# Order of the split-operand matmuls: column block outside, the three passes inside

## The chip, the cores and the metric

The kernel runs on one core of a Trainium2 chip. The metric is the device time of one launch in microseconds (us), the median over several runs. Inputs and weights lie in HBM, as do the outputs; the layout of the weights into slabs is prepared before the launch.

## The reference

One inference step of a two-layer decoder trunk, for 1024 prompt tokens and for 8 sequences of 4 new tokens each (1056 token columns in all), with a model width of 1024. Layer 0 mixes tokens with a multi-scale retention of 4 heads, layer 1 with a sliding-window attention of 16 query heads and 4 key heads. Each layer ends in a feed-forward block of width 4096:

```python
hp = rms_norm(xp, norm_mix[i])
op, sp = retention(hp, s0, pos_p, ret_w_in[r], ret_w_out[r])      # layer 0
op, k1, v1 = swa_prompt(hp, pos_p, swa_w_qkv[a], ...)             # layer 1
xp = xp + op
a = relu(rms_norm(xp, norm_ffn[i]) @ w_up);  xp = xp + (a * a) @ w_down
```

All of it is float32, and nearly all of the arithmetic is the projections: activations of 1056 rows times weight matrices with 1024 or 4096 rows.

## The kernel before, in words

Activations are kept transposed, features on the 128 partitions and the 1056 tokens along the free axis. A projection is done in output tiles of 128 features, and its inner dimension in steps of 128. A weight slab holds four such steps for one output tile (128 x 512 values).

To reach float32 accuracy with float32r matmuls, every operand of a projection is held as two float32r parts: a high part (`whi` for weights, `hhi` or `ahi` for activations) and the remainder (`wlo`, `hlo` or `alo`). ScalarE makes `whi` by a cast (lines 659 and 774), VectorE makes `wlo` by a subtraction (lines 1003 and 1272). A product is then three passes: `whi` times high, `whi` times low, `wlo` times high, all summed into the same place of PSUM.

Two functions on TensorE issue these passes.

- `passes` (line 1687) does one step of 128 in the inner dimension, for all 1056 tokens. They are cut into `NTB = 3` column blocks of `TB = 352`, and each block has a PSUM bank of its own: banks 0 to 2 for even output tiles `m`, banks 3 to 5 for odd ones. It issues nine matmuls (line 1692): the loop over the three passes is outside, that over the three blocks inside. Its callers are `product` (one output tile: `n_slabs` slabs of four steps), `products`, `first_products` and, in `attention_out`, `slab`.
- `half_product` (line 1947) is used in the feed-forward chunks from the second on, where four blocks of a product are replaced by sums and differences so that fewer multiplications are needed. It works on 528 tokens, as two column blocks of `QT = 264` in two banks, and takes four steps of the inner dimension. Per step it issues six matmuls (line 1953), passes outside, blocks inside.

Each matmul instruction brings its own load of the stationary operand, a 128x128 weight tile.

What sets the order: TensorE runs its program as it is written. Ahead of a slab it waits for `w_lo` (the slab has been split), at the start of an output tile for `mt_free` (VectorE has read the bank set out), and where the activations have just been made for `h_lo` or `a_lo`. There is no wait inside `passes` or `half_product`. The last matmul of a slab increments `slab_used`; on that semaphore wait ScalarE's splits of a later slab into the same ring slot, and VectorE's read-out of the finished bank set, one instruction for three banks (`add_x`, line 1041; `read_normed`, line 1036).

Between the projections of the retention layer stand the chunk steps (line 1823). They hold products with split operands of their own: line 1845 issues six matmuls of 512 columns that go to banks 0 and 1 in turn, and lines 1851 to 1853 issue three of 512 columns that add into one bank.

Of the kernel before, what the change touches and what calls it, by code (L numbers as in the profile page):

```python
# [32 lines left out]
TB, NTB = 352, 3  # L33
# [77 lines left out]
def trunk(nc, xT, weights, tables, attn_tables, consts, ret_masks, ret_decays, attn_consts,  # L111
          state_in, cache_k, cache_v, yT, state_p, kp_out, vp_out, state_s, ks_out, vs_out):
    with ExitStack() as ctx:
        base = (nc.sbuf_base + 31) // 32 * 32

        def at(name, offset, shape, dt):
            return nc.alloc_sbuf_tensor_at(name, shape, dt, offset=base + offset)
# [22 lines left out]
        whi = at("whi", o_whi, [P, RING, 512], F32R)  # L140
        wlo = at("wlo", o_wlo, [P, RING, 512], F32R)
# [1544 lines left out]
        def _(pe):  # L1686
            def passes(m, slot, s, k, hi, lo, first, last):

                w = slice(k * P, (k + 1) * P)
                for j, (a, b) in enumerate(((whi, hi), (whi, lo), (wlo, hi))):  # L1690
                    for t in range(NTB):
                        mm = pe.matmul(ps[:, 3 * (m % 2) + t, 0:TB], a[:, slot, w],  # L1692
                                       b[:, s * KG + k, t * TB:(t + 1) * TB],
                                       start=(first and j == 0), stop=(last and j == 2))
                return mm

            def product(m, mt, quad, i0, n_slabs, hi, lo, k_ready=None, between=None, more=0, within=None):

                for s in range(n_slabs):
                    i = i0 + s  # L1700
                    pe.wait_ge(w_lo, quad * 4 + (i + 1 + more))
                    if s == 0 and not (isinstance(mt, int) and mt < 2):
                        pe.wait_ge(mt_free, mt - 1)
                    for k in range(KG):
                        if k_ready is not None:
                            pe.wait_ge(k_ready[0], k_ready[1] + (s * KG + k + 1))
                        mm = passes(m, i % RING, s, k, hi, lo, s == 0 and k == 0, s == n_slabs - 1 and k == KG - 1)
                        if within is not None and s == 1 and k == 1:
                            within()
                    mm.then_inc(slab_used, 1)  # L1710
                    if between is not None:
                        between(s)

            def products(m, mt, quad, i0, a0, ahi=ahi, alo=alo, more=0):


                for j in range(2):
                    pe.wait_ge(w_lo, quad * 4 + (i0 + j + 1 + more))
                    pe.wait_ge(mt_free, mt + (j - 1))
                    for k in range(KG - 1):  # L1720
                        if j == 0:
                            pe.wait_ge(a_lo, a0 + (k + 1))
                        passes(m + j, (i0 + j) % RING, 0, k, ahi, alo, k == 0, False)
                pe.wait_ge(a_lo, a0 + KG)
                for j in range(2):
                    passes(m + j, (i0 + j) % RING, 0, KG - 1, ahi, alo, False, True).then_inc(slab_used, 1)
                for j in range(2, DT):
                    product(m + j, mt + j, quad, i0 + j, 1, ahi, alo, more=more)
# [218 lines left out]
            def half_product(e, pair, hi, lo, adds=False):  # L1947

                for k in range(KG):
                    w = slice(k * P, (k + 1) * P)  # L1950
                    for a, b in ((whi, hi), (whi, lo), (wlo, hi)):
                        for t in range(2):
                            mm = pe.matmul(ps[:, 2 * pair + t, 0:QT], a[:, e % RING, w],  # L1953
                                           b[:, k, t * QT:(t + 1) * QT],
                                           start=(not adds and k == 0 and b is hi and a is whi),
                                           stop=(k == KG - 1 and a is wlo), skip_group_check=adds)
                mm.then_inc(slab_used, 1)

            def ffn(c, f, mt0):
# [16 lines left out]
                for q in range(2):  # L1976
                    e = 7 * q
                    part(e)
                    if q:
                        pe.wait_ge(r_done, block_count(c, f, 0, 0) + 1)  # L1980
                    else:
                        pe.wait_ge(mt_free, mt - 1)
                    half_product(e, 0, *quarter(0, 0))
                    part(e + 1)
                    pe.wait_ge(mt_free, mt + 2 * q)
                    pe.wait_ge(formed, FORMS * f + 28)
                    half_product(e + 1, 2, *t1)
                    part(e + 2)
                    if q:
                        pe.wait_ge(c_read, read(0, 4))  # L1990
                    half_product(e + 2, 1, *t2)
                    part(e + 3)
                    pe.wait_ge(p1_kept, c * 2 + (14 * f - 2 + q + 1))
                    half_product(e + 3, 0, *quarter(1, 0), True)
                    part(e + 4)
                    if q:
                        pe.wait_ge(c_read, read(0, 2))
                    pe.wait_ge(formed, FORMS * (f + 1))
                    half_product(e + 4, 3, *t3)
                    part(e + 5)  # L2000
                    pe.wait_ge(c_read, read(q, 1))
                    half_product(e + 5, 1, *quarter(0, 1))
                    part(e + 6)
                    pe.wait_ge(c_read, read(q, 3))
                    half_product(e + 6, 2, *quarter(1, 1), True)
# [416 lines left out]
```

## Time and profile before

| what | value |
|---|---|
| median of 3 runs | 2820.53 us (2818.31 to 2820.87) |
| profiled execution, its own time | 2821.41 us |
| profiled execution, span of the instructions | 2819.6 us |
| mean granted TensorE clock | 0.996 of full speed |
| PE (matmuls) busy | 2781.0 us, 18344 instructions |
| PEld (weight loads) busy | 2658.4 us, 18344 instructions |
| DVE / ACT / POOL busy | 1534.3 / 802.8 / 146.9 us |

How to read it: PE is TensorE's matmul stream and PEld the loads of stationary operands, which run beside it. A matmul's record lasts from its start until its last result is written, so the records of successive matmuls overlap, and the time that one costs in a row of many is the distance between starts, not the mean duration. DVE is VectorE, ACT ScalarE, POOL GpSimd.

### The profile page before, as it was taken

How to read it: one execution, taken by the hardware profiler on the slowest of the kernel's cores; microseconds unless marked ns; L12 is line 12 of the kernel's file. 1: busy time of each engine (PE TensorE's matmuls, PEld its weight loads, DVE VectorE, ACT ScalarE, POOL GpSimd, SP SyncE). 2: the span in 40 equal slices, each digit the busy share in tenths (PEclk: the TensorE clock that was granted, in tenths of full speed). 3: DMA queues.
4: the chain of work that ended last, by engine and by line, in shares of the span. 5: the costliest groups of instructions: out<-in, count | busy, mean ns of one | idle time of the engine just before them, and what ended most of it. 6: DMA issues, size and time to landing. Idle time of an engine off the chain costs nothing.

```text
span 2819.6 us, 45099 instructions
## 1 busy us (share of the span) xinstructions
PE 2781.0 (99%) x18344; PEld 2658.4 (94%) x18344; DVE 1534.3 (54%) x2136; ACT 802.8 (28%) x1462; POOL 146.9 (5%) x114
## 2 busy tenths in 40 slices
PE   8999999999999999999999999999999999999999
PEld 8889969978996999999999999986899999999999
DVE  6543554454345577445554466457557654455544
ACT  3231132123113333223322242136323322233221
POOL 0000000000000110000000012124320000000000
PEclk9999999999999999999999999999999999999999
DMA  3232142122214111112111122230011111121112
GB/s 136 75 112 62 31 150 64 47 86 90 62 42 141 42 45 46 41 45 60 52 44 38 45 64 81 65 98 16 23 45 42 49 46 41 45 60 48 45 41 91
DMA packets 91237, 173.18 MB, mean 61 GB/s; under 512 B 9936, under 2 KB 15312, under 8 KB 90448
## 3 DMA queue, kind: packets, MB, share of 16 engines
q1 hardware_dynamic: 89200, 166.10, 18.6%
q10 hardware_dynamic: 1920, 5.41, 0.9%
q8 instruction: 87, 1.43, 0.2%
q14 instruction: 30, 0.25, 0.0%
HBM read 142.54 MB, written 25.56 MB: 60 GB/s over the span
## 4 chain that ended last, share of the span: by engine, by line
PE 93%; DVE 4%; DMA 1%; ACT 1%; issue 1%; POOL 0%; SPq 0%; DVEq 0%; ACTq 0%; POOLq 0%
PE ps L1692 61%; PE ps L1953 20%; PE ps L1832 2%; PE ps L1845 1%; PE ps L1734 1%; PE ps L2192 1%; PE ps L2165 1%; PE ps L2176 1%; DVE wlo L1003 1%; DMA s<-in_state_in 1%; PE ps L1820 1%; PE ps L1874 1%; PE ps L1787 1%; PE ps L1805 0%; DVE x L1041 0%
## 5 line engine op out<-in xcount | busy, mean ns | idle before, releaser
L1041 DVE TENSOR_TENSOR x<-ps,x 128x1056 f32<-128x1056 f32 x168 | 211.0, 1256 | 511.0 <-PE ps L1692 510.9
L1692 PE MATMUL ps<-ahi,whi 128*128 128x352 f32 x1920 | 414.9, 324 | 3.4 <-DVE x L1041 3.4
L1692 PE MATMUL ps<-alo,whi 128*128 128x352 f32 x1920 | 415.4, 324 | 0.0
L1692 PE MATMUL ps<-ahi,wlo 128*128 128x352 f32 x1920 | 412.1, 323 | 0.0
L1692 PE MATMUL ps<-hhi,whi 128*128 128x352 f32 x1824 | 400.4, 328 | 10.3 <-DVE hlo L1011 8.6
L1692 PE MATMUL ps<-hlo,whi 128*128 128x352 f32 x1824 | 396.4, 326 | 0.0
L1692 PE MATMUL ps<-hhi,wlo 128*128 128x352 f32 x1824 | 392.7, 324 | 0.0
L774 ACT CAST whi<-wraw 128x512 fp32r<-128x512 f32 x252 | 156.0, 619 | 628.7 <-PE ps L1692 440.0
L1692 PEld LDWEIGHTS ps<-ahi,whi 128*128 128x128 f32 x1920 | 325.3, 188 | 5.8 <-issue 5.7
L1692 PEld LDWEIGHTS ps<-ahi,wlo 128*128 128x128 f32 x1920 | 328.0, 189 | 0.0
L1692 PEld LDWEIGHTS ps<-alo,whi 128*128 128x128 f32 x1920 | 326.6, 188 | 0.0
L1692 PEld LDWEIGHTS ps<-hhi,whi 128*128 128x128 f32 x1824 | 309.3, 189 | 11.7 <-DVE hlo L1011 8.6
L1692 PEld LDWEIGHTS ps<-hhi,wlo 128*128 128x128 f32 x1824 | 312.7, 189 | 0.0
L1692 PEld LDWEIGHTS ps<-hlo,whi 128*128 128x128 f32 x1824 | 312.4, 189 | 0.0
L1003 DVE TENSOR_TENSOR wlo<-wraw,whi 128x512 fp32r<-128x512 f32 x200 | 169.1, 861 | 194.8 <-ACT whi L659 194.2
L659 ACT CAST whi<-wraw 128x512 fp32r<-128x512 f32 x200 | 122.3, 617 | 406.8 <-PE ps L1692 399.5
L1272 DVE TENSOR_TENSOR wlo<-wraw,whi 128x512 fp32r<-128x512 f32 x252 | 179.1, 711 | 56.1 <-ACT whi L774 56.1
L1953 PE MATMUL ps<-hhi,wlo 128*128 128x264 f32 x896 | 183.2, 286 | 0.0
L1953 PE MATMUL ps<-hlo,whi 128*128 128x264 f32 x896 | 182.7, 285 | 0.0
L1953 PE MATMUL ps<-hhi,whi 128*128 128x264 f32 x896 | 182.0, 284 | 0.0
L1953 PEld LDWEIGHTS ps<-hhi,whi 128*128 128x128 f32 x896 | 140.6, 189 | 0.0
L1953 PEld LDWEIGHTS ps<-hhi,wlo 128*128 128x128 f32 x896 | 139.3, 188 | 0.0
(224 smaller groups left out, 3398.0 us busy)
## 6 DMA issues: line engine op xcount, KB each, us to landing
wraw<-in_weights SPq DMA_DIRECT2D x424, 256.0 KB, 2.6
s<-in_state_in SPq DMA_DIRECT2D x32, 512.0 KB, 4.1
out_state_s<-s SPq DMA_DIRECT2D x32, 512.0 KB, 4.1
zr<-z_a ACTq DMA_DIRECT2D x40, 132.0 KB, 2.4
x<-in_xT SPq DMA_DIRECT2D x8, 528.0 KB, 8.0
rope_tab<-in_tables SPq DMA_DIRECT2D x4, 1056.0 KB, 5.3
out_yT<-x SPq DMA_DIRECT2D x8, 528.0 KB, 2.7
out_state_p<-s_ret SPq DMA_DIRECT2D x4, 512.0 KB, 4.1
```

The lines of the kernel that those rows point to most:

```text
L659: act.copy(whi[:, i % RING, :], wraw[:, i % RING, :]).then_inc(w_hi, 1)
L774: act.copy(whi[:, e % RING, :], part_source(e)).then_inc(w_hi, 1)
L1003: dve.tensor_tensor(wlo[:, i % RING, :], wraw[:, i % RING, :], f32(whi[:, i % RING, :]), ALU.subtract).then_inc(w_lo, 1)
L1041: dve.tensor_tensor(blocks(x[:, k, :]), bank_set(m), blocks(x[:, k, :]), ALU.add).then_inc(mt_free, 1)
L1272: dve.tensor_tensor(wlo[:, e % RING, :], part_source(e), f32(whi[:, e % RING, :]), ALU.subtract).then_inc(w_lo, 1)
L1692: mm = pe.matmul(ps[:, 3 * (m % 2) + t, 0:TB], a[:, slot, w], b[:, s * KG + k, t * TB:(t + 1) * TB], start=(first and j == 0), stop=(last ...
L1734: mm = pe.matmul(ps[:, 7, 2 * c:2 * c + 2], squares[:, t:t + P], select, start=True, stop=True)
L1787: mm = pe.transpose(ps[:, v_bank(e, half), c * P:(c + 1) * P], tmp[:, e, t:t + P], ident)
L1820: mm = pe.transpose(ps[:, 4, e * P:(e + 1) * P], o_tok[:, e * P:(e + 1) * P], ident)
L1832: pe.matmul(ps[:, bank, :], qk[:, j, tok], s_ret[:, j, :], start=(j == 0), stop=False)
L1845: mm = pe.matmul(ps[:, j, :], keys[:, c % 2, j * P:(j + 1) * P], values[:, c, :], start=(n == 0), stop=(n == 2))
L1953: mm = pe.matmul(ps[:, 2 * pair + t, 0:QT], a[:, e % RING, w], b[:, k, t * QT:(t + 1) * QT], start=(not adds and k == 0 and b is hi and a ...
```

## The change

The two loops that issue the passes are exchanged, in both functions. The number of matmuls, their operands, their banks, the waits and the increments stay the same; only the order of the nine (or six) matmuls of a step is another one. In `passes`, before: block 0, 1, 2 with (`whi`, high), then block 0, 1, 2 with (`whi`, low), then block 0, 1, 2 with (`wlo`, high). After: block 0 with the three pairs, then block 1, then block 2. The last matmul of the step is the same in both.

```diff
             def passes(m, slot, s, k, hi, lo, first, last):
                 w = slice(k * P, (k + 1) * P)
-                for j, (a, b) in enumerate(((whi, hi), (whi, lo), (wlo, hi))):
-                    for t in range(NTB):
+                for t in range(NTB):
+                    for j, (a, b) in enumerate(((whi, hi), (whi, lo), (wlo, hi))):
                         mm = pe.matmul(ps[:, 3 * (m % 2) + t, 0:TB], a[:, slot, w],
                                        b[:, s * KG + k, t * TB:(t + 1) * TB],
                                        start=(first and j == 0), stop=(last and j == 2))
...
                 for k in range(KG):
                     w = slice(k * P, (k + 1) * P)
-                    for a, b in ((whi, hi), (whi, lo), (wlo, hi)):
-                        for t in range(2):
+                    for t in range(2):
+                        for a, b in ((whi, hi), (whi, lo), (wlo, hi)):
                             mm = pe.matmul(ps[:, 2 * pair + t, 0:QT], a[:, e % RING, w],
                                            b[:, k, t * QT:(t + 1) * QT],
                                            start=(not adds and k == 0 and b is hi and a is whi),
```

## Rows read from the trace of the kernel before

**Rows 1.** The page: busy time of each engine, the chain's shares

```profile
PE 2781.0 (99%) x18344; PEld 2658.4 (94%) x18344; DVE 1534.3 (54%) x2136; ACT 802.8 (28%) x1462; POOL 146.9 (5%) x114
...
PE 93%; DVE 4%; DMA 1%; ACT 1%; issue 1%; POOL 0%; SPq 0%; DVEq 0%; ACTq 0%; POOLq 0%
PE ps L1692 61%; PE ps L1953 20%; PE ps L1832 2%; PE ps L1845 1%; PE ps L1734 1%; PE ps L2192 1%; PE ps L2165 1%; PE ps L2176 1%; DVE wlo L1003 1%; DMA s<-in_state_in 1%; PE ps L1820 1%; PE ps L1874 1%; PE ps L1787 1%; PE ps L1805 0%; DVE x L1041 0%
```

**Rows 2.** Waits of PE, longest first: us in total, times, longest

```profile
PE ps L1692 <- DVE hlo L1011: 8.6, 1, 8.6
```

**Rows 3.** Groups of instructions by line: busy us, mean ns | idle before, releaser

```profile
L1041 DVE TENSOR_TENSOR x<-ps,x 128x1056 f32<-128x1056 f32 x168 | 211.0, 1256 | 511.0 <-PE ps L1692 510.9
L1692 PE MATMUL ps<-ahi,whi 128*128 128x352 f32 x1920 | 414.9, 324 | 3.4 <-DVE x L1041 3.4
...
L1692 PE MATMUL ps<-hhi,whi 128*128 128x352 f32 x1824 | 400.4, 328 | 10.3 <-DVE hlo L1011 8.6
...
L1953 PE MATMUL ps<-hhi,wlo 128*128 128x264 f32 x896 | 183.2, 286 | 0.0
...
L1953 PE MATMUL ps<-t_hi,wlo 128*128 128x264 f32 x672 | 136.7, 285 | 0.0
```

**Rows 4.** The chain in order of time, feed-forward chunks: start us, us, what

```profile
1130.77 46.51 PE ps L1692 x288
1177.27 41.10 PE ps L1953 x336
```

**Rows 5.** Timeline of PE, two steps of `passes`: start us, us

```profile
59.87 0.65 PE L1692 MATMUL ps<-hhi,whi 128*128 128x352 f32 x3
60.35 0.65 PE L1692 MATMUL ps<-hlo,whi 128*128 128x352 f32 x3
60.84 0.65 PE L1692 MATMUL ps<-hhi,wlo 128*128 128x352 f32 x3
61.32 0.65 PE L1692 MATMUL ps<-hhi,whi 128*128 128x352 f32 x3
```

**Rows 6.** Weight loads of line 1692, count: duration ns min/median/max, first and last start

```profile
L1692 PEld LDWEIGHTS ps<-ahi,whi x1920: 186/188/193, 211.7 to 2813.8; 128*128 128x128 f32 x192
...
L1692 PEld LDWEIGHTS ps<-ahi,wlo x1920: 187/188/192, 212.7 to 2814.7; 128*128 128x128 f32 x192
```

**Rows 7.** Timeline of PE, one chunk step of the retention

```profile
614.07 0.63 PE L1845 MATMUL ps<-v_hi,k_lo 128*128 128x512 f32 x2
614.53 0.62 PE L1845 MATMUL ps<-v_lo,k_hi 128*128 128x512 f32 x2
615.00 0.60 PE L1805 MATMUL ps<-qk 128*128 128x128 f32 x4
...
615.89 0.40 PE L1852 MATMUL ps<-v_lo,sc_hi 128*128 128x512 f32 x1
616.12 0.40 PE L1853 MATMUL ps<-v_hi,sc_lo 128*128 128x512 f32 x1
616.36 0.60 PE L1820 MATMUL ps<-cst,o_tok 128*128 128x128 f32 x4
```

**Rows 8.** The chain in order of time, chunk steps of the retention

```profile
608.17 1.38 PE ps L1845 x6
...
610.44 0.23 PE ps L1852
610.68 0.24 PE ps L1853
...
613.70 1.46 PE ps L1845 x6
```

**Rows 9.** Stretches: busy us (x) of PE, PEld, DVE, ACT, POOL; granted clock

```profile
0.00:100.00 100.00, 90.78 (x554) 90.19 (x555) 59.88 (x72) 31.48 (x39) 0.76 (x5) 0.98 0.30 107
...
1100.00:1700.00 600.00, 600.00 (x4267) 600.00 (x4266) 331.34 (x441) 179.35 (x286) 14.27 (x6) 1.00 0.16 48
1700.00:2050.00 350.00, 342.30 (x2348) 301.01 (x2347) 207.05 (x316) 120.37 (x367) 99.40 (x90) 0.98 0.21 57
```

## The prediction

> **What bounds the kernel now.** I read the page first. TensorE's matmul stream is busy for 2781.0 of 2819.6 us, no other engine for more than 54%, and the chain that ended last runs through TensorE for 93% of the span, 61% on line 1692 and 20% on line 1953 [rows 1]. These are the two lines that the change reorders, so any price per matmul reaches the end almost undiluted. What TensorE waits for is small: the longest wait in the whole run is one of 8.6 us, for the first normed activations [rows 2]. The other side of the hand-over does wait: VectorE's read-out of finished bank sets idles 511.0 us, nearly all of it for the matmuls of line 1692 [rows 3]. TensorE feeds the others, not they it.
>
> Next comes how many reordered matmuls there are and what each costs. Line 1692 has three groups of 1920 and three of 1824, together 11232; line 1953 three of 896 and three of 672, together 4704 [rows 3], which shows one row of each size. Their mean durations (324 and 286 ns) are no price, since the records overlap. The price is the distance between starts. In the feed-forward chunks the chain crosses 288 matmuls of line 1692 in 46.51 us and 336 of line 1953 in 41.10 us without a break [rows 4]: 161.5 and 122.3 ns each. So 11232 x 161.5 ns = 1814 us and 4704 x 122.3 ns = 575 us, 2389 us or 85% of the span.
>
> **The change part by part.** It removes nothing and adds nothing. Matmuls, weight loads, waits and increments keep their number, and the last matmul of a step, the one whose end VectorE and ScalarE wait for, is the same. No wait stands between two of the exchanged matmuls, so none is moved and no other engine's order changes; no DMA is touched. What moves is which matmul follows which, and this can cost or save in three ways.
>
> First, the bank. Today every one of these matmuls writes another bank than the one before it. Afterwards two of three follow a matmul into the same bank: 11232 x 2/3 = 7488 on line 1692 and 4704 x 2/3 = 3136 on line 1953, 10624 in all. The trace of before has no 352- or 264-column pair of that kind, but it has a 512-column one: lines 1851 to 1853 add three times into one bank, while line 1845 goes to two banks in turn. In one bank, from the start of 1852 over that of 1853 to that of the matmul behind, two matmuls take 616.36 - 615.89 = 0.47 us, 235 ns each; in two banks four matmuls take 615.00 - 614.07 = 0.93 us, 232.5 ns each [rows 7]. The same-bank records lie over each other as the others do: 1853 starts 0.23 us after 1852, whose record lasts 0.40 us [rows 7], so it does not wait for the earlier sum to be finished. Upper end: in the chain, 1852 and 1853 take 0.23 and 0.24 us, mean 235 ns, against 1.38 us / 6 = 230 ns for the least disturbed six of line 1845 [rows 8]; 5 ns x 10624 = +53 us. Lower end: from 161.5 ns at 352 columns and 122.3 ns at 264 [rows 4], a column costs 39.2 / 88 = 0.445 ns and each matmul a fixed 161.5 - 352 x 0.445 = 4.7 ns. If that fixed part were the price of going to another bank and vanished within one, it would be -4.7 ns x 10624 = -50 us. Starts in these rows are given to 0.01 us, so a distance taken over two matmuls is uncertain by about 5 ns, and the difference of 2.5 ns in [rows 7] is inside that. I take 0.
>
> Second, the weights. Today a step of `passes` loads `whi` six times and then `wlo` three times, so 2 of 9 loads bring another tile than the load before; afterwards 6 of 9. On line 1953 it goes from 2 of 6 to 4 of 6. That is 4 x 1248 + 2 x 784 = 6560 more loads of another tile. They are hidden if a new tile costs what a repeated one does, and the rows say so: the loads of the first pass and of the `wlo` pass have the same minimum, median and maximum within 1 ns [rows 6], and the three matmuls of a pass take 0.48 to 0.49 us whether the weights stay (`whi` to `whi`), or change in the course of them (`wlo` to the next `whi`) [rows 5]. From the same rows the bound is 0.01 us on a pass of three matmuls, or 3 ns a matmul: 6560 x 3 ns = 20 us either way. I take 0, since no row has a load that differs.
>
> Third, the moving operand: it now goes from the high tile to the low one and back at every matmul, where today it does so three times in nine. The passes with the high and with the low part take the same 0.48 to 0.49 us [rows 5], and the busy times of all groups agree. This lies within the 3 ns of the second point and gets no bound of its own.
>
> The clock. In the long stretch of feed-forward chunks, where the banks are cycled at every matmul and PE is busy for 600.00 of 600 us, the granted clock is 1.00, which is the 2.4 GHz level; it falls to 0.98 only at the start and in the attention stretch, where PE has gaps [rows 9]. The Trainium skill speaks for a gain here: its page TensorE: Matmul & The Clock Gate, section A second HAM failure mode: psum-queue depth-cycling, says that cycling through PSUM banks every iteration can leave micro-idles in which the clock swings between its levels. This trace does not bear it out: no low clock stands in the stretch that cycles most. By the page the clock loss would come back; by the row there is none to recover.
>
> **The sum.** 0 + 0 + 0 on the profiled execution's 2821.41 us (span 2819.6 and 1.8 around it), which is 0.9 us above the median of the three runs, 2820.53. I predict 2821 us.
>
> **The rivals.** About 0.2%, or 5.6 us, is what a measurement of this kernel can tell from no change. Spread over the 10624 same-bank followers that is 0.53 ns each, less than the rows of before resolve. No change is therefore the likeliest case and not a safe one.
>
> Slower: the same-bank turn. A matmul that adds into the bank which the one before it is still writing is held for a few ns. For it: the 2.5 ns of [rows 7]. Against it: the rounding, and that 1852 to 1853 at 0.23 us [rows 8] is as quick as any. At 2.5 ns it is +27 us, 2848; it decides from 0.53 ns on and ends at 2874 with 5 ns.
>
> Faster: the bank change has a price now, and two of three go. Whole, the fixed 4.7 ns give 2771 us; a third of it 2804. For it: the fixed part exists. Against it: at 512 columns 0.445 x 512 + 4.7 = 232.5 ns is what two banks show, and the one bank shows no less, 235 [rows 7].
>
> Slower: the new weight tiles. They cost where a repeated one does not, at the bound +20 us, 2841. Against it: [rows 5, 6].
>
> Faster by the clock: the swings that cycling through banks may cause end. The whole loss is (1 - 0.996) x 2820 = 11 us, so 2810 us at most; against it, [rows 9]. This is the rule of the Trainium skill named above (TensorE: Matmul & The Clock Gate).
>
> That the exchange does not do what it says I rule out by the code: the order of issue is the program's order, and no load is left out when weights repeat (18344 loads for 18344 matmuls [rows 1], with three equal ones in a row today), so no saving of loads is lost either.
>
> **How the numbers follow.** No change 0.56; same-bank turn 0.26; new weight tiles 0.04; bank change saved 0.12; clock 0.02. Slower 0.26 + 0.04 = 0.30, faster 0.12 + 0.02 = 0.14, same 0.56. The likeliest case alone spans 2815 to 2827. For 8 in 10 the range goes down to 2812, which leaves out most of the faster cases, about 0.09, and up to 2848, the same-bank turn at 2.5 ns, which leaves out about 0.10 above.
>
> **What would show it.** In the changed trace the chain's pieces of 288 and 336 matmuls keep 46.5 and 41.1 us. With the same-bank turn both grow, and in a step the second and third matmul of a block come later than the first of the next block; at 2.5 ns the pieces would be 46.99 and 41.66 us. With the bank change saved both shrink. If new weight tiles cost, the distance grows where `wlo` enters and leaves and not between the two `whi` matmuls, though these share a bank too. The waits of TensorE should stay those of before; if a wait for VectorE's read-out grew in the chunks instead, my claim that nothing outside TensorE is touched would be wrong.

## The result: 23 us faster

The median goes from 2819.42 us (4 runs) to 2796.36 us (4 runs, 2792.05 to 2799.15); the ratio on record is 0.9928 with a 95% interval of 0.9915 to 0.994, which is 17 to 24 us; the ratio of the two medians, 0.9918, lies inside it. I had forecast 2821 us and no change, with a range from 2812 us; the time lies below it.

The profiled execution took 2794.76 us (span 2793.0). Its page, busy time of each engine and the costliest groups (busy us, mean ns | idle before, releaser), against [rows 1, 3]:

```profile
PE 2754.4 (99%) x18344; PEld 2633.4 (94%) x18344; DVE 1533.9 (55%) x2136; ACT 803.0 (29%) x1462; POOL 146.8 (5%) x114
...
L1692 PE MATMUL ps<-ahi,whi 128*128 128x352 f32 x1920 | 618.2, 322 | 3.7 <-DVE x L1041 3.7
...
L1692 PE MATMUL ps<-hhi,whi 128*128 128x352 f32 x1824 | 592.6, 325 | 10.2 <-DVE hlo L1011 8.3
...
L1041 DVE TENSOR_TENSOR x<-ps,x 128x1056 f32<-128x1056 f32 x168 | 211.0, 1256 | 502.1 <-PE ps L1692 502.1
...
L1953 PE MATMUL ps<-hhi,wlo 128*128 128x264 f32 x896 | 253.7, 283 | 0.0
```

The counts are the same, TensorE is as full as before, and VectorE's read-out still waits for it. The busy time of a group has jumped, from 414.9 to 618.2 us for 1920 matmuls, and this is no cost: records overlap, a group's busy time counts an overlap inside the group once, and now matmuls of the same group no longer stand side by side. 618.2 us is 1920 x 322 ns. Who took that number for a price would find a kernel that got slower.

The price is in the chain, in order of time (start us, us, what), against [rows 4]:

```profile
1119.82 46.09 PE ps L1692 x288
1165.90 40.67 PE ps L1953 x336
```

A piece of 288 matmuls went from 46.51 to 46.09 us, 161.5 to 160.0 ns each; a piece of 336 from 41.10 to 40.67 us, 122.3 to 121.0 ns. Over the whole run that is 0.42 / 288 x 11232 = 16.4 us and 0.43 / 336 x 4704 = 6.0 us, together 22.4 us. The spans of the two profiled executions differ by 26.6 us; the rest goes with the clock, as the stretches show (busy us (x) of PE, PEld, DVE, ACT, POOL; granted clock), against [rows 9]:

```profile
0.00:100.00 100.00, 89.82 (x565) 89.23 (x566) 61.12 (x74) 32.83 (x41) 0.76 (x5) 1.00 0.31 107
...
1100.00:1700.00 600.00, 598.53 (x4270) 597.88 (x4270) 333.36 (x436) 179.94 (x287) 19.32 (x8) 1.00 0.17 52
1700.00:2050.00 350.00, 343.91 (x2380) 304.04 (x2379) 205.79 (x313) 118.24 (x362) 98.20 (x89) 0.99 0.20 53
```

The first stretch has 1.00 where it had 0.98, the attention stretch 0.99 where it had 0.98. That differs from run to run: the four runs of the changed kernel have mean clocks of 0.998, 0.999, 0.997 and 0.996 and times of 2794.76, 2792.05, 2797.96 and 2799.15 us. The last has the clock of the profiled execution before, 0.996 and 2821.41 us, and at that equal clock the difference is 22.3 us. The clock is given to 0.001, which is about 2.8 us, so this agrees with the 22.4 us of the pieces only as closely as that; the kernel before also had executions at 0.996 that took 2820.4 to 2821.1 us.

The timeline of PE (start us, us), against [rows 5], shows the new order and nothing else that is new:

```profile
59.76 0.32 PE L1692 MATMUL ps<-hhi,whi 128*128 128x352 f32 x1
59.92 0.32 PE L1692 MATMUL ps<-hlo,whi 128*128 128x352 f32 x1
60.08 0.32 PE L1692 MATMUL ps<-hhi,wlo 128*128 128x352 f32 x1
60.24 0.32 PE L1692 MATMUL ps<-hhi,whi 128*128 128x352 f32 x1
```

### The profile page after: what moved, and what is told of

Same layout as the page of the kernel before. It is cut to its first block, busy times and chain, and to the rows that moved or that the text cites. A ratio compares the mean times of both kernels' runs of the same rounds, so it can differ in the third digit from the quotient of the medians.

```text
span 2793.0 us, 45099 instructions
## 1 busy us (share of the span) xinstructions
PE 2754.4 (99%) x18344; PEld 2633.4 (94%) x18344; DVE 1533.9 (55%) x2136; ACT 803.0 (29%) x1462; POOL 146.8 (5%) x114
## 3 DMA queue, kind: packets, MB, share of 16 engines
q10 hardware_dynamic: 1920, 5.41, 0.9%
## 4 chain that ended last, share of the span: by engine, by line
PE 93%; DVE 4%; DMA 1%; ACT 1%; issue 1%; SPq 0%; POOL 0%; DVEq 0%; ACTq 0%; POOLq 0%
PE ps L1692 61%; PE ps L1953 20%; PE ps L1832 2%; PE ps L1845 1%; PE ps L1734 1%; PE ps L2192 1%; PE ps L2176 1%; PE ps L2165 1%; DVE wlo L1003 1%; DMA s<-in_state_in 1%; PE ps L1820 1%; PE ps L1874 1%; PE ps L1787 1%; PE ps L1805 0%; PE ps L1741 0%
## 5 line engine op out<-in xcount | busy, mean ns | idle before, releaser
L1692 PE MATMUL ps<-ahi,whi 128*128 128x352 f32 x1920 | 618.2, 322 | 3.7 <-DVE x L1041 3.7
L1692 PE MATMUL ps<-ahi,wlo 128*128 128x352 f32 x1920 | 620.6, 323 | 0.0
L1692 PE MATMUL ps<-alo,whi 128*128 128x352 f32 x1920 | 620.0, 323 | 0.0
L1692 PE MATMUL ps<-hhi,whi 128*128 128x352 f32 x1824 | 592.6, 325 | 10.2 <-DVE hlo L1011 8.3
L1692 PE MATMUL ps<-hhi,wlo 128*128 128x352 f32 x1824 | 590.6, 324 | 0.0
L1692 PE MATMUL ps<-hlo,whi 128*128 128x352 f32 x1824 | 590.2, 324 | 0.0
L1692 PEld LDWEIGHTS ps<-hhi,whi 128*128 128x128 f32 x1824 | 344.1, 189 | 11.6 <-DVE hlo L1011 8.3
L1692 PEld LDWEIGHTS ps<-hhi,wlo 128*128 128x128 f32 x1824 | 344.2, 189 | 0.0
L1953 PE MATMUL ps<-t_hi,whi 128*128 128x264 f32 x672 | 190.9, 284 | 0.3 <-issue 0.2
L1953 PE MATMUL ps<-t_hi,wlo 128*128 128x264 f32 x672 | 190.6, 284 | 0.0
```

## The experiments

All of them keep the number of matmuls, waits and increments. The code cuts show the lines that matter: where only line 1692 of `passes` is shown and nothing else is said, `half_product` has the like edit, and the flags that begin and end a sum are left out. The two pieces of the chain, 288 and 336 matmuls in the feed-forward chunks, repeat within 0.01 us inside a run, and kernels that read the moving operand at the same sequence of starts agree to 0.01 us as well (288 matmuls in 46.08 or 46.09 us in six kernels, in 46.51 us in three), so a profile alone tells differences of a thousandth apart. Ratios are given where a kernel was timed in several rounds.

### Is it the bank?

The first theory was the faster rival of the prediction: a matmul that adds into the bank of the one before is cheaper. Two kernels separate bank and order.

The new order with the banks rotating (line 1953 likewise, with two banks):

```diff
-                        mm = pe.matmul(ps[:, 3 * (m % 2) + t, 0:TB], a[:, slot, w],
+                        mm = pe.matmul(ps[:, 3 * (m % 2) + (t + j) % 3, 0:TB], a[:, slot, w],
```

> The order of the changed kernel (block outside, passes inside), but the bank of each matmul rotates, so that again every matmul writes another bank than the one before it; the sums mix passes of different blocks, so the projections' values are not the reference's. The weight tiles and moving tiles come in the order of the changed kernel. Theory A (the gain is the bank: a matmul that adds into the bank of the one before saves 0.42 us / 192 = 2.2 ns at 352 columns and 0.43 us / 224 = 1.9 ns at 264): the gain is gone, the chain's pieces of 288 and 336 matmuls are back at 46.5 and 41.1 us, about 2819 us. Theory B (the gain is the order of the operands, moving and stationary): the pieces stay at 46.09 and 40.67 us, about 2796 us.

```profile
1169.18 40.68 PE ps L1953 x336
1209.86 46.08 PE ps L1692 x288
```

Median 2797.76 us, ratio 0.9941 (0.9923 to 0.9959). The whole gain is there although every matmul changes the bank.

The old order with one bank from the second step on:

```diff
-                        mm = pe.matmul(ps[:, 3 * (m % 2) + t, 0:TB], a[:, slot, w],
+                        mm = pe.matmul(ps[:, 3 * (m % 2) + (t if first else 0), 0:TB], a[:, slot, w],
...
-                            mm = pe.matmul(ps[:, 2 * pair + t, 0:QT], a[:, e % RING, w],
+                            mm = pe.matmul(ps[:, 2 * pair + (t if k == 0 else 0), 0:QT], a[:, e % RING, w],
```

> The order of the kernel before (passes outside, blocks inside), but from the second step of each product on all blocks add into the bank of the first block; the other banks hold only the first step, so the projections' values are not the reference's. 216 of 288 and 252 of 336 matmuls then follow one into their own bank. Theory A (the bank): 46.51 - 216 x 2.2 ns = 46.04 us and 41.10 - 252 x 1.9 ns = 40.62 us, about 2793 us in all. Theory B (the operands' order): 46.5 and 41.1 us, about 2819 us.

```profile
1126.87 46.51 PE ps L1692 x288
1173.38 41.10 PE ps L1953 x336
```

Median 2816.98 us, ratio 1.0 (0.9991 to 1.001): nothing gained in one bank. Theory A is wrong both ways.

### Which operand's order?

The first kernel takes the passes in another order:

```diff
-                    for j, (a, b) in enumerate(((whi, hi), (whi, lo), (wlo, hi))):
+                    for j, (a, b) in enumerate(((whi, hi), (wlo, hi), (whi, lo))):
```

> The changed kernel with the three passes in another order, (whi, high), (wlo, high), (whi, low): the banks come as in the changed kernel, the moving tile repeats once and the weight tile changes at each matmul. It computes the same. Theory A (the bank): pieces as in the changed kernel, 46.1 and 40.7 us, about 2796 us. Theory B (the operands' order): they move by 0.1 us or more, to either side.

```profile
1123.12 46.08 PE ps L1692 x288
1169.20 40.67 PE ps L1953 x336
```

2798.09 us, ratio 0.9942 (0.9925 to 0.9958). The order of the parts within a block does not count. These are theory A's numbers, and theory B, as it stood here, missed: it had both operands in it, and the order of the weight tiles turns out to be worth nothing below.

The other puts the block loop outside of the slab's four steps:

```diff
+                for t in range(NTB):
+                    for k in range(KG):
+                        for j, (a, b) in enumerate(((whi, hi), (whi, lo), (wlo, hi))):
+                            mm = pe.matmul(ps[:, 3 * (m % 2) + t, 0:TB], a[:, slot, k * P:(k + 1) * P],
...
```

> The changed kernel with the block loop outside of the four steps of a slab too, so that twelve matmuls in a row add into one bank (but for the products that wait step by step). It computes the same. Theory A (the bank): followers in their own bank go from 2 of 3 to 11 of 12, pieces 46.51 - 264 x 2.2 ns = 45.93 us and 41.10 - 308 x 1.9 ns = 40.51 us; over the whole run another 11232 / 4 x 2.2 ns + 4704 / 4 x 1.9 ns = 8.4 us less, about 2788 us. Theory B (the operands' order): not below the changed kernel by that amount; 46.1 and 40.7 us within some 0.2 us, no direction foretold.

This reached `half_product` and the slabs that `product` issues, but not those of the chunks' pieces of 288, which call `passes` themselves. The chain (line 1967 is `half_product`'s matmul here):

```profile
1169.12 40.84 PE ps L1967 x336
1209.96 46.08 PE ps L1692 x288
```

2797.0 us, ratio 0.9934 (0.9918 to 0.9951). In `half_product` it is a little dearer than the changed kernel, 40.84 against 40.67 us; twelve in one bank bring nothing, which agrees with the first two.

Now a crossing of the stationary and the moving operand. First the old order of blocks with the new sequence of weight tiles:

```diff
-                        mm = pe.matmul(ps[:, 3 * (m % 2) + t, 0:TB], a[:, slot, w],
+                        mm = pe.matmul(ps[:, 3 * (m % 2) + t, 0:TB], (whi, whi, wlo)[t][:, slot, w],
...
-                    for a, b in ((whi, hi), (whi, lo), (wlo, hi)):
+                    for j, b in enumerate((hi, lo, hi)):
...
-                            mm = pe.matmul(ps[:, 2 * pair + t, 0:QT], a[:, e % RING, w],
+                            mm = pe.matmul(ps[:, 2 * pair + t, 0:QT], (whi, whi, wlo)[(2 * j + t) % 3][:, e % RING, w],
```

> A crossing. Blocks, moving tiles and banks come in the order of the kernel before, the weight tiles in that of the changed kernel (whi, whi, wlo from matmul to matmul); so some products take the other weight part than they should, and the projections' values are not the reference's. The bank is out by the first two experiments. Theory W (the loads: one that repeats the tile of the load before costs more than one that brings another; repeats go from 7 to 3 of 9 and from 4 to 2 of 6, so 0.42 us / 128 = 3.3 ns and 0.43 us / 112 = 3.8 ns for each that goes): 46.1 and 40.7 us for the pieces of 288 and 336, about 2797 us. Theory M (the moving operand: going on to the next column block of the same tile costs more than staying in the block): 46.5 and 41.1 us, about 2817 us.

```profile
1126.80 46.51 PE ps L1692 x288
1173.31 41.10 PE ps L1953 x336
```

2816.79 us, ratio 1.0003 (0.9993 to 1.0012). Then the new order of blocks with the old sequence of weight tiles:

```diff
-                        mm = pe.matmul(ps[:, 3 * (m % 2) + t, 0:TB], a[:, slot, w],
+                        mm = pe.matmul(ps[:, 3 * (m % 2) + t, 0:TB], (whi, whi, wlo)[t][:, slot, w],
...
-                        for a, b in ((whi, hi), (whi, lo), (wlo, hi)):
-                            mm = pe.matmul(ps[:, 2 * pair + t, 0:QT], a[:, e % RING, w],
+                        for j, b in enumerate((hi, lo, hi)):
+                            mm = pe.matmul(ps[:, 2 * pair + t, 0:QT], (whi, whi, wlo)[(3 * t + j) // 2][:, e % RING, w],
```

> The other crossing. Blocks, moving tiles and banks come in the order of the changed kernel, the weight tiles in that of the kernel before (whi for the first two thirds of a step, then wlo); again some products take the other weight part, and the projections' values are not the reference's. Theory W (loads that repeat a tile cost more): 46.5 and 41.1 us, about 2817 us. Theory M (the order of the moving operand): 46.1 and 40.7 us, about 2797 us.

```profile
1121.71 46.08 PE ps L1692 x288
1167.79 40.67 PE ps L1953 x336
```

2796.5 us, ratio 0.9924 (0.9906 to 0.9942). The time goes with the moving operand alone. Two kernels with one part left out agree. With `whi` in all passes:

```diff
-                    for j, (a, b) in enumerate(((whi, hi), (whi, lo), (wlo, hi))):
+                    for j, (a, b) in enumerate(((whi, hi), (whi, lo), (whi, hi))):
```

> The changed kernel with whi in all three passes, so the product of wlo with the high part is left out and one of whi put in its place. Within a step all loads then repeat one tile: 8 of 9 and 5 of 6. Theory W: slower than the kernel before, 46.51 + 32 x 3.3 ns = 46.6 us and 41.10 + 56 x 3.8 ns = 41.3 us. Theory M: 46.1 and 40.7 us as in the changed kernel.

```profile
1123.44 46.08 PE ps L1692 x288
1169.52 40.68 PE ps L1953 x336
```

One run, 2796.72 us. And with the high part in all passes:

```diff
-                    for j, (a, b) in enumerate(((whi, hi), (whi, lo), (wlo, hi))):
+                    for j, (a, b) in enumerate(((whi, hi), (whi, hi), (wlo, hi))):
```

> The changed kernel with the high part as the moving tile in all three passes, so the product of whi with the low part is left out and one with the high part put in its place. The weight tiles come as in the changed kernel; the moving tile is the same block three times. Theory W: 46.1 and 40.7 us as in the changed kernel. Theory M, in the form that staying in a block is what saves: 46.1 and 40.7 us or less; in the form that changing between the high and the low tile saves: back towards 46.5 and 41.1 us.

```profile
1119.94 46.08 PE ps L1692 x288
1166.02 40.68 PE ps L1953 x336
```

One run, 2794.76 us. Neither the repeat of a weight tile nor the change between the high and the low tile matters. What is left is where in a tile the moving block begins.

### What about the place of the moving block?

Blocks of 352 columns begin 1408 bytes apart, 5.5 x 256, and a step of the inner dimension is 4224 bytes, 16.5 x 256; so their starts have two alignments to 256 bytes, 128 bytes apart, counted from the tile's begin. Blocks of 264 columns begin 1056 bytes apart, 4.125 x 256, so theirs differ by 32 bytes as well. Four kernels change the starts. The old order with starts that are alike to 256 bytes within a step:

```diff
-                                       b[:, s * KG + k, t * TB:(t + 1) * TB],
+                                       b[:, s * KG + k, (0, 320, 704)[t]:(0, 320, 704)[t] + TB],
...
-                                           b[:, k, t * QT:(t + 1) * QT],
+                                           b[:, k, (0, 256)[t]:(0, 256)[t] + QT],
```

> The crossings leave the moving operand alone. In the kernel before, each matmul of 352 columns starts 1408 bytes after the one before it, which is 5.5 times 256 bytes, so within a step the starts alternate between two alignments. This kernel has the order of the kernel before, but the blocks are read at columns 0, 320 and 704 (and 0 and 256 where there are two), so that all starts of a step are alike to 256 bytes; some columns are read twice and some not at all, so the projections' values are not the reference's. The count of matmuls that start at another place than the one before is that of the kernel before. Theory M1 (any change of the start costs, 0.42 us / 192 = 2.2 ns): 46.5 and 41.1 us. Theory M2 (a change of the alignment costs): 46.1 and 40.7 us or near them. Theory M3 (going on exactly where the one before ended costs): no two blocks abut here, so 46.1 and 40.7 us too.

```profile
1122.51 45.98 PE ps L1692 x288
1168.49 41.24 PE ps L1953 x336
```

At 352 columns the old order is now as quick as the new one, and a little quicker, so M1 is out there; at 264 columns it is slower than either, which no theory had foretold. One run, 2801.72 us.

The old order with the blocks reversed:

```diff
-                    for t in range(NTB):
+                    for t in (2, 1, 0):
```

> The kernel before with the blocks taken from the last to the first within each pass; it computes the same. The starts change as often and alternate as before, but no matmul goes on where the one before it ended. Theories M1 and M2: 46.5 and 41.1 us, about 2817 us. Theory M3 (abutting blocks cost): 46.1 and 40.7 us, about 2797 us.

```profile
1128.30 46.50 PE ps L1692 x288
1174.80 41.05 PE ps L1953 x336
```

One run, 2817.97 us. No block goes on where the last one ended, and the time at 352 columns is the old one: M3 is out.

The new order with the second matmul of each block shifted by 64 columns, and the same by 32 columns:

```diff
-                                       b[:, s * KG + k, t * TB:(t + 1) * TB],
+                                       b[:, s * KG + k, t * TB + (j == 1) * (64, 64, -64)[t]:(t + 1) * TB + (j == 1) * (64, 64, -64)[t]],
```

> The changed kernel, but the second matmul of each block, the one with the low part, reads its columns 64 further on (256 bytes; 64 back in the last block), so the correction from the low part is taken from other tokens. Every matmul now starts at another place than the one before, with the same alignment to 256 bytes within a block. Theory M1 (any change of the start): 46.5 and 41.1 us. Theory M2 (a change of the alignment) and M3 (abutting): 46.1 and 40.7 us.

```profile
1121.49 46.08 PE ps L1692 x288
1167.58 40.68 PE ps L1953 x336
```

> The same with 32 columns (128 bytes), so that the alignment to 256 bytes changes within a block at each matmul. Theories M1 and M2: 46.5 and 41.1 us. Theory M3 (abutting): 46.1 and 40.7 us.

```profile
1123.63 46.08 PE ps L1692 x288
1169.71 40.89 PE ps L1953 x336
```

One run each, 2796.79 and 2800.27 us. The first rules out M1 in both functions and fits M2; the second speaks against M2: with 128 bytes the alignment changes at every matmul and 352 columns cost nothing more. So it is not the count of changes. But it might still be the sequence: written as 0 and 1 for the two alignments to 256 bytes, an even step is 010 010 010 in the kernel before (also with reversed blocks), 000 111 000 in the changed one, 010 101 010 with the 32-column shift, and 000 000 000 in the aligned one; odd steps have 0 and 1 exchanged.

That was tested directly: the new order, with starts shifted so that line 1692 runs through the old sequence.

```diff
-                                       b[:, s * KG + k, t * TB:(t + 1) * TB],
+                                       b[:, s * KG + k, t * TB + ((0, 32, 0), (-32, 0, -32), (0, -32, 0))[t][j]:(t + 1) * TB + ((0, 32, 0), (-32, 0, -32), (0, -32, 0))[t][j]],
```

> The changed kernel, line 1692 alone altered: order, banks and weight tiles stay, but the starts of the moving blocks are moved by 32 columns (128 bytes) up or down so that their alignment to 256 bytes follows, matmul by matmul, the sequence of the kernel before (0 1 0, 0 1 0, 0 1 0 in even steps of the inner dimension, 1 0 1 three times in odd ones; 0 for a start at a multiple of 256 bytes, counted from the tile's begin, 1 for one 128 bytes on). Some columns are taken from other tokens, so the projections' values are not the reference's. Theory P (the time of a row of matmuls hangs on the sequence of these alignments and on nothing else of the order): the piece of 288 goes back to 46.5 us, though no block is left until its three passes are done; the piece of 336 stays at 40.67. Theory R (leaving the block's place in SBUF costs, and 128 bytes is too near to be leaving it, as with the shift of 32 columns before): 46.1 us.

```profile
1125.56 46.49 PE ps L1692 x288
1172.05 40.68 PE ps L1953 x336
```

One run, 2807.25 us. The piece is back at the old length, in the new order, with three matmuls in a row into one bank and one after another from one block. Theory R would have had 46.1. The untouched line 1953 keeps its gain. The packed traces, whose start times are in ns, show it matmul by matmul. In the kernel before, over its 13 unbroken stretches of 288, the mean distance from one start to the next runs from 159.2 to 164.2 ns and depends on the place in a period of 18 matmuls, two steps; after the first 18 of a stretch the kernel with the pattern has the same distance at each of the 18 places within 0.1 ns, and so has the one with reversed blocks.

Then the old order with all starts at one alignment (line 1953 with starts of its own, not shown):

```diff
-                                       b[:, s * KG + k, t * TB:(t + 1) * TB],
+                                       b[:, s * KG + k, ((0, 320, 704), (32, 352, 672))[k % 2][t]:((0, 320, 704), (32, 352, 672))[k % 2][t] + TB],
```

> The order of the kernel before, with all starts of the moving blocks moved to one alignment to 256 bytes, in every step and both functions (blocks of 352 columns begin at columns 0, 320, 704 in even steps and at 32, 352, 672 in odd ones; the others likewise), so some tokens are read twice and some not, and the projections' values are not the reference's. Theory P: the piece of 288 is at or below the 45.98 us that it took with one change of alignment in nine matmuls. Theory R (leaving the block's place costs): 46.5 us, as each matmul reads another place. For the piece of 336 there is no ground for a number: with equal starts within a step it took 41.24 us.

```profile
1122.57 46.08 PE ps L1692 x288
1168.64 40.88 PE ps L1958 x336
```

One run, 2803.12 us. It is as quick as the changed kernel at 352 columns, so R is wrong again; but it isn't below the 45.98 us of the kernel with one change in nine, as P had it. Fewer changes are not quicker as such.

A finer step:

```diff
-                                       b[:, s * KG + k, t * TB:(t + 1) * TB],
+                                       b[:, s * KG + k, t * TB + (j == 1) * (16, 16, -16)[t]:(t + 1) * TB + (j == 1) * (16, 16, -16)[t]],
```

> The changed kernel with the second matmul of each block read 16 columns (64 bytes) further on (back in the last block), so the correction from the low part comes from other tokens. 256 bytes of shift cost nothing in either function; 128 bytes cost nothing at 352 columns and 0.22 us of the piece of 336. Theory P with only the halves of 256 bytes counting: 46.1 and 40.7 us. Theory P with finer alignments counting: both pieces differ from 46.08 and 40.67 us by 0.1 us or more.

```profile
1127.63 46.34 PE ps L1692 x288
1173.97 40.85 PE ps L1953 x336
```

One run, 2810.96 us. Both pieces are longer by 0.26 and 0.18 us, so alignments finer than 128 bytes count as well.

### A version to beat both

The changed kernel with the twelve triples of a slab sorted by their start's alignment (line 1953's order is left alone):

```diff
...
+                order = [(t, k) for side in range(2) for t in range(NTB) for k in range(KG) if (t + k) % 2 == side]
+                if s_count[0] % 2:
+                    order = order[KG * NTB // 2:] + order[:KG * NTB // 2]
+                s_count[0] += 1
...
+                for t, k in order:
+                    for j, (a, b) in enumerate(((whi, hi), (whi, lo), (wlo, hi))):
...
```

> A version that may beat both; it computes the same. As the changed kernel, but wherever a whole slab is multiplied at once line 1692's twelve triples (three blocks by four steps) are taken in the order of their start's alignment to 256 bytes: first the six of one alignment, then the six of the other, turned round from slab to slab, so that the alignment changes about once in 36 matmuls in place of 3 in 9. Theory P: 159.6 ns or less a matmul where it applies in place of 160.0, about 0.4 ns x 9700 = 4 us less than the changed kernel, 2792 us. Theory R (leaving the place): nothing gained, about 2797 us.

```profile
1123.48 11.52 PE ps L1692 x72
1135.00 34.55 PE ps L1706 x216
1169.55 40.65 PE ps L1974 x336
```

2794.24 us over 5 runs, ratio 0.9924 (0.9909 to 0.9938); the changed kernel's interval covers it. The sorted part takes 34.55 us for 216, 160.0 ns each, the same as the unsorted, where theory P had 159.6 ns or less. It does not beat the changed kernel: 160.0 ns is where most of the sequences tried here end, and the kernel before had the worst of them at 352 columns.

## Why the prediction was wrong

**What bounds the kernel: right.** TensorE still sets the time, and the longest wait of PE is what it was, as the waits of the changed kernel show (us in total, times, longest), against [rows 2]:

```profile
PE ps L1692 <- DVE hlo L1011: 8.3, 1, 8.3
PE ps L1845 <- DVE k_lo L1111: 4.2, 4, 1.0
PE ps L1692 <- DVE x L1041: 3.7, 5, 1.2
```

That a price per matmul reaches the end almost undiluted was right too: the 22.4 us of the pieces agree with the 22.3 us between executions at equal clock, as closely as that clock is known.

**The bank: right at 0,** by the rotating banks (gain kept) and the single bank (no gain). The faster rival foretold the sign, and the marker that I gave for it, both pieces shrinking, came true; the mechanism was another. A marker that two causes share proves neither.

**The weight tiles: right at 0,** by the crossing and by the kernel with `whi` alone.

**The moving operand: the step that failed.** I wrote that passes with the high and the low part take the same time, "the busy times of all groups agree", and gave the point "no bound of its own". That compares the tiles, and the tiles indeed do not matter. What the exchange altered was the sequence of start addresses, and it was worth -0.42 us per 288 and -0.43 us per 336 matmuls, -22.4 us in the sum where I had put 0. [rows 5] could not price it, since all of its matmuls run through the old sequence; the honest entry was "not seen in this trace". A sign of it was there, below the 0.01 us of these rows: equal matmuls started 159.2 to 164.2 ns apart by their place in two steps, so something in the order did have a price. The 3 ns a matmul that I had allowed on 6560 loads would have been the right size for it: half of it, 1.5 ns, on all of the 15936 matmuls is 24 us.

**The clock: right.** The granted clock in the stretch of chunks is 1.00 before and after, so nothing came back there. The rule of the Trainium skill, page TensorE: Matmul & The Clock Gate, section A second HAM failure mode: psum-queue depth-cycling, does not show in this kernel: rotating the banks at every matmul in the new order left the pieces at 46.08 and 40.68 us, with mean clocks of 0.996 to 0.999 in its four runs, as in the changed kernel's four.

**The chances.** I had seen that 0.53 ns on each same-bank follower is enough to leave the band of no change, and still gave faster 0.14. What was missing was not a finer row but a case for the effects that the trace could not hold.

**What stays open.** That the sequence of the moving starts decides is shown at 352 columns from both sides, by taking it away (aligned and constant starts in the old order) and by putting it back (the pattern in the new one, place by place). At 264 columns the crossing shows that it is the moving operand, and shifts and aligned starts move the time, but the old sequence was not put into the new order. Why the distance between starts depends on it was not found: counts of changes do not order the results (none in nine 46.08, one 45.98, three 46.08, seven 46.51, nine 46.08 us). No run moved the tiles themselves in SBUF.

## What to carry to other kernels

In this kernel, where TensorE hardly waits, 0.8% of the time lay in the sequence of addresses at which its matmuls begin to read, and of all that the profile shows only the distance between starts gave its price; in another kernel, measure that over an unbroken piece of the chain, not from durations or busy times. When loops are exchanged, list every sequence that they drive (banks, weight tiles, moving starts), and give each one that the trace shows in one order only a bound and a chance. To find which of them it is, cross them: give one operand the old sequence and the other the new.

## What the runs showed that I had not expected

The moving starts' alignment matters to less than 128 bytes: 64 bytes of shift in one matmul of three cost 0.26 us per 288 matmuls. The best piece at 352 columns, 45.98 / 288 = 159.7 ns a matmul, came from the old order of the loops, with starts that are alike within a step.
